# Earlier signals for halves of banks, and scans, bias copies and a split at other steps, in a three-layer block kernel

### What is the reference?

```python
def rglru_mixer(xa, ga, ...):
    ...
    _, h = lax.associative_scan(combine, (a, u), axis=1)
    return h.astype(xa.dtype) * jax.nn.gelu(ga)

def hybrid_layer(x, ...):
    h = rms_norm_2(x, norm_g[0])
    proj = h @ w_in
    ...
    y_a = rglru_mixer(lru_x, lru_g, conv_w, conv_b, lru_w_gates, lru_b_gates, lru_lambda)
    y_b = nsa_mixer(nsa_q, nsa_kv, nsa_gate, rel_table, cmp_pos, cmp_w1, cmp_w2)
    y_c = gla_mixer(gla_q, gla_k, gla_v, gla_og, gla_lr, gla_wa2, gla_ba, gla_norm)
    gates = jax.nn.sigmoid(merge_logit.reshape(B_, S_, N_BRANCH, D_))
    merged = (gates[:, :, 0] * (y_a @ w_branch[0])
              + gates[:, :, 1] * (y_b @ w_branch[1])
              + gates[:, :, 2] * (y_c @ w_branch[2]))
    x = x + rms_norm_2(merged @ w_out, norm_g[1])
    ...
```

### Which lines change?

In the three loops that fill a pair of halves, TensorE also counts up `closed` after block q = 1 of the second half. ScalarE's `tokens` waits for that before q = 0, and for the tile's `used` only before q = 2. In `gla_branch` `tokens` also comes ahead of the next high part. In `lru_branch` the scans move from steps 14 to 17 to steps 16 to 19, the multiplications from 16 to 17, the highs from 18 to 19 and the lows from 19 to 20. In `nsa_front` the loads of the bias rows begin at step 2 and their copies at step 4 (before: 0 and 1). `split_source` is gone: the split of the sum is done in the last steps of `gla_branch`, two steps behind the sum.

```diff
@@ first_mixer, nsa_front and gla_branch: TensorE, in dense() @@
+                if half == 1 and q == 1:
+                    mm.then_inc(c.closed.sem, 1)
@@ first_mixer (gla_branch and the "v" tiles of nsa_front alike): ScalarE, in tokens() @@
-            w.wait_used(act, t0 + d)
+            act.wait_ge(c.closed.sem, cb + pairs.index(d - 1) + 1)
             for q in range(TT):
+                if q == 2:
+                    w.wait_used(act, t0 + d)
@@ lru_branch: GpSimd @@
-            if 16 <= d < 20:
-                for k in (2 * d - 32, 2 * d - 31):
+            if 17 <= d < 21:
+                for k in (2 * d - 34, 2 * d - 33):
@@ lru_branch: ScalarE @@
-            if 18 <= d < 22:
-                high(2 * d - 36)
-                high(2 * d - 35)
+            if 19 <= d < 23:
+                high(2 * d - 38)
+                high(2 * d - 37)
@@ lru_branch: VectorE @@
-            if 14 <= d < 18:
-                scan(2 * d - 28)
-                scan(2 * d - 27)
-            if 19 <= d < 23:
-                low(2 * d - 38)
-                low(2 * d - 37)
+            if 16 <= d < 20:
+                scan(2 * d - 32)
+                scan(2 * d - 31)
+            if 20 <= d < 24:
+                low(2 * d - 40)
+                low(2 * d - 39)
@@ nsa_front: SyncE @@
-            if d < 8:
-                for h in (2 * d, 2 * d + 1):
+            if 2 <= d < 10:
+                for h in (2 * d - 4, 2 * d - 3):
@@ nsa_front: VectorE @@
-            if 1 <= d < 9:
-                block_bias(2 * d - 2)
-                block_bias(2 * d - 1)
+            if 4 <= d < 12:
+                block_bias(2 * d - 8)
+                block_bias(2 * d - 7)
@@ gla_branch: ScalarE @@
         for d in range(len(GLA_TILES)):
+            if d - 1 in range(first["og"], first["m"]) and GLA_TILES[d - 1][2] == 1:
+                tokens(d - 1)
             w.high_to(act, t0 + d + 2)
...
-            if d - 1 in range(first["og"], first["m"]) and GLA_TILES[d - 1][2] == 1:
-                tokens(d - 1)
...
+                if n >= 2:
+                    sum_high(n - 2)
+        sum_high(KD - 2)
+        sum_high(KD - 1)
@@ gla_branch: VectorE @@
             if kind in ("p", "b"):
                 gated(d - 1)
+            if kind == "b" and n >= 2:
+                sum_low(n - 2)
...
+        sum_low(KD - 2)
+        sum_low(KD - 1)
@@ second_block @@
-            sb = c.s_low.n
-            c.on.scalar(lambda act: act.wait_ge(c.merged_done.sem, c.merged_done.n))
-            split_source(c, merged, c.h_hi, c.h_lo)
+            sb = c.s_low.n - KD
```

More of the change, by code:

```diff
@@ L683, in ffn @@
     return scratch[1]
[L686 to L702, removed]
 def plan_merge(w, w_in, i):
@@ L1039, in first_mixer @@
     t0 = w.take(N_TILES + KD)
-    fb, kb = c.chunk_out.n, c.token_out.n
+    fb, kb, cb = c.chunk_out.n, c.token_out.n, c.closed.n
     sum_on, turn_on, root_on, columns_on, invert_on, done = finish_norm(c, acc, True)
@@ L1046, in first_mixer @@
     pairs = [d for d, tile in enumerate(TILES) if tile[0] not in BY_FEATURE and tile[2] == 0]
+    c.closed.n += len(pairs)
     unit_at = {d: u for u, d in enumerate(UNIT_AT)}
@@ L2131, in nsa_front @@
     features = [d for d, tile in enumerate(FRONT_TILES) if tile[0] in ("kv", "k", "q")]
+    cb = c.closed.n
+    c.closed.n += 2
     HID, OUT, SCORE, TURN = 2, 4, 2, 6
@@ L2298, in tokens @@
             kind, i, half = FRONT_TILES[d]
-            w.wait_used(act, t0 + d)
+            if kind == "v":
+                act.wait_ge(c.closed.sem, cb + i + 1)
             for q in range(TT):
+                if q == (0 if kind == "gate" else 2):
+                    w.wait_used(act, t0 + d)
                 if kind == "gate":
@@ L2923, in _, with sum_high @@
     def _(act):
+        def sum_high(n):
+            act.wait_ge(*c.merged_done.at(KD + n + 1))
+            act.activation(c.h_hi[:, n, :], merged[:, n, :], ACT.Copy).then_inc(c.s_high.sem, 1)
         def tokens(d):
             kind, i, half = GLA_TILES[d]
-            w.wait_used(act, t0 + d)
+            act.wait_ge(c.closed.sem, cb + pairs.index(d - 1) + 1)
             dst = m.og if kind == "og" else m.v
             for q in range(TT):
+                if q == 2:
+                    w.wait_used(act, t0 + d)
                 act.activation(dst[:, q, i * 2 * P:(i + 1) * 2 * P], ps[:, q // 2, (q % 2) * 2 * P:(q % 2 + 1) * 2 * P],
@@ L3018, in low, with sum_low @@
             dve.tensor_tensor(m.p_lo[:, k, :], y[:, k, :], m.p_hi[:, k, :].bitcast(F32), ALU.subtract).then_inc(c.s_low.sem, 1)
+        def sum_low(n):
+            dve.wait_ge(c.s_high.sem, hb + 2 * KD + n + 1)
+            dve.tensor_tensor(c.h_lo[:, n, :], merged[:, n, :], c.h_hi[:, n, :].bitcast(F32), ALU.subtract).then_inc(c.s_low.sem, 1)
         def gated(d):
@@ L3124, in gla_branch @@
         x.n += KD
-    for x in (c.up_out, c.merged_done, c.s_high, c.s_low):
+    for x in (c.up_out, c.merged_done):
         x.n += 2 * KD
+    for x in (c.s_high, c.s_low):
+        x.n += 3 * KD
     for name, total in GLA_SEMS.items():
```

### What does the profiler show before the change?

One profiled execution on the slowest core, in us unless ns is written; L12 is line 12 of the kernel. 1 busy time (PEld: TensorE's weight loads), 2 busy tenths in 40 slices (PEclk: granted clock), 3 DMA queues, 4 the chain that ended last, 5 costly groups with the idle time before them and its releaser, 6 DMA issues.

```text
span 3520.7 us, 41655 instructions
## 1 busy us (share of the span) xinstructions
PE 3384.7 (96%) x16998; PEld 2740.3 (78%) x16998; DVE 1215.5 (35%) x2069; ACT 1245.6 (35%) x1890; POOL 1381.7 (39%) x612
## 2 busy tenths in 40 slices
PE   7999999999999999999999999889999999999998
PEld 5888786888888888787888887778666796778886
DVE  4220565332203220755422117631455333432201
ACT  3222444433214221544523234311455442343322
POOL 5444421354445444421544455632111341334442
PEclk9999999999999999999999999989999999999999
DMA  6332321233333332311233223354232421223321
GB/s 124 96 96 98 89 61 43 72 92 100 97 96 96 96 96 91 89 55 43 73 105 99 96 86 97 87 119 108 66 86 67 136 72 43 74 76 97 101 96 54
DMA packets 474506, 305.02 MB, mean 87 GB/s; under 512 B 78328, under 2 KB 447256, under 8 KB 474316
## 3 DMA queue, kind: packets, MB, share of 16 engines
q1 hardware_dynamic: 463256, 302.31, 29.9%
q10 hardware_dynamic: 11060, 0.04, 0.2%
HBM read 295.67 MB, written 6.64 MB: 86 GB/s over the span
## 4 chain that ended last, share of the span: by engine, by line
PE 83%; DVE 9%; ACT 3%; issue 2%; DVEq 1%; ACTq 1%; SPq 1%; DMA 0%; POOL 0%; POOLq 0%
PE ps L495 36%; PE ps L513 16%; PE ps L1121 4%; PE ps L2829 4%; PE ps L2813 3%; PE ps L2231 2%; PE ps L1316 2%; DVE h_lo L384 2%; PE ps L2553 2%; PE ps L1113 1%; PE ps L1201 1%; PE ps L1919 1%; PE ps L2575 1%; DVE neg L2630 1%; PE ps L2885 1%
## 5 line engine op out<-in xcount | busy, mean ns | idle before, releaser
L179 POOL TENSOR_TENSOR w_lo<-w_raw,w_hi 128x1024 fp32r<-128x1024 f32 x518 | 1278.1, 2470 | 2078.8 <-ACT w_hi L171 2078.5
L171 ACT ACTIVATE w_hi<-w_raw 128x1024 fp32r<-128x1024 f32 x518 | 544.0, 1054 | 1091.5 <-PE ps L513 443.8
L495 PE MATMUL ps<-h_hi,w_hi 128*128 128x512 f32 x1952 | 772.3, 396 | 27.4 <-DVE h_lo L384 17.7
L495 PE MATMUL ps<-h_lo,w_hi 128*128 128x512 f32 x1952 | 762.0, 390 | 0.0
L495 PE MATMUL ps<-h_hi,w_lo 128*128 128x512 f32 x1952 | 761.7, 390 | 0.0
L495 PEld LDWEIGHTS ps<-h_hi,w_hi 128*128 128x128 f32 x1952 | 367.6, 188 | 116.9 <-DVE h_lo L384 14.9
L495 PEld LDWEIGHTS ps<-h_lo,w_hi 128*128 128x128 f32 x1952 | 367.9, 188 | 78.6 <-issue 4.0
L495 PEld LDWEIGHTS ps<-h_hi,w_lo 128*128 128x128 f32 x1952 | 367.6, 188 | 77.1
L513 PE MATMUL ps<-a_lo,w_hi 128*128 128x512 f32 x800 | 311.6, 389 | 0.0
L513 PE MATMUL ps<-a_hi,w_hi 128*128 128x512 f32 x800 | 311.6, 389 | 0.0
L513 PE MATMUL ps<-a_hi,w_lo 128*128 128x512 f32 x800 | 311.6, 389 | 0.0
(11 more groups left out here) (482 smaller groups left out, 5263.5 us busy)
## 6 DMA issues: line engine op xcount, KB each, us to landing
w_raw<-in_w_in_dram SPq DMA_DIRECT2D x128, 512.0 KB, 3.8
w_raw<-in_ffn_w_gate_dram SPq DMA_DIRECT2D x88, 512.0 KB, 3.8
w_raw<-in_ffn_w_up_dram SPq DMA_DIRECT2D x88, 512.0 KB, 3.7
w_raw<-in_ffn_w_down_dram SPq DMA_DIRECT2D x88, 512.0 KB, 3.4
w_raw<-in_w_ffn_in_dram SPq DMA_DIRECT2D x44, 512.0 KB, 3.7
w_raw<-in_w_out_dram SPq DMA_DIRECT2D x24, 512.0 KB, 3.4
w_raw<-in_w_ffn_out_dram SPq DMA_DIRECT2D x22, 512.0 KB, 3.2
w_raw<-in_w_branch_dram SPq DMA_DIRECT2D x16, 512.0 KB, 3.5
```

Of the source, the lines that this page charges most:

```text
L171: act.activation(self.hi[:, s, :, :], self.raw[:, s, :, :], ACT.Copy).then_inc(self.halved[s], 1)
L179: pool.tensor_tensor(self.lo[:, s, :, :], self.raw[:, s, :, :], self.hi[:, s, :, :].bitcast(F32), ALU.subtract)\
L495: mm = pe.matmul(out, w, (c.h_hi, c.h_lo)[low][:, k, :], start=(k == 0 and i == 0), stop=(k == KD - 1 and i == 2))
```

### How long did it take before?

| what | value |
|---|---|
| time, median of 3 (lowest to highest) | 3519.44 us (3519.24 to 3524.3) |
| the profiled execution: its time, its span | 3522.48 us, 3520.7 us |
| TensorE busy | 3384.7 us (96%) |
| VectorE, ScalarE, GpSimd busy | 1215.5, 1245.6, 1381.7 us |
| mean granted TensorE clock | 0.985 |
| TensorE waits for ScalarE's `gv` in the third mixer (L2813, L2829) | 3.1 us in 3, 1.0 us in 1 |
| TensorE waits for `z` (L1121) and `mo` (L1316) in the two first mixers | 1.5 us in 2, 1.9 us in 2 |
| TensorE waits for `v_slc` (L2214) | 2.0 us in 1 |
| TensorE waits for `lru_ga` (L495) | 3.4 us in 2 |
| a product by feature in `lru_branch` (L495 x24) | 5.5 us |
| GpSimd, two multiplications of scanned rows (L1883), from 2218.90 | 3.57 us |

### What was expected?

TensorE, busy 96% of the span, was taken as the bound, so closed gaps were counted: 8 + 8 + 4.5 + 3 + 2.5 = 26 us, taking 3519.4 to 3493 us, range 3485 to 3503 us.

### Faster or slower?

The kernel now needs 0.68% less time.

The changed kernel takes 3498.05 us (median of 6 runs, 3495.91 to 3501.49); the kernel before took 3522.44 us in 6 runs (3519.24 to 3527.02). The ratio is 0.9932, with a 95% interval of 0.9922 to 0.9942: 24 us less. The profiled executions differ by the same amount, 3520.7 us before and 3496.4 us after, so their stages can be set against each other.

What follows compares the result with a forecast made beforehand.

Steps and rivals of the forecast that it cites:

- the third mixer: In the third mixer, waits of about 1 us per pair of halves for ScalarE's og and gv all go: 8 us.
- The front: In the front, VectorE's 9.7 us wait goes; gate products begin at about 2332.1 instead of 2339.99 us: 8 us.
- The same signal for `z` and `mo`: For z, mo and v_slc, the early signal takes about 4.5 of the 5.4 us of waits.
- The split of the sum: Ahead of the product with w_out, the one wait of 3.0 us goes entirely: 3 us.
- The recurrence: In the recurrence, waits are 5.8 us (merged) and 3.4 us (lru_ga); scans slow beside GpSimd, so only 2.5 us go.

### Why was the prediction nearly right, and where it was wrong?

The forecast was 26 us less, 3519.4 to 3493 us; 24.4 us were measured, 3522.44 to 3498.05 us. Most of the 5 us between 3493 and the measured median is the starting value, since the kernel before took 3 us more in these runs. The sum came out well because errors of its terms cancelled: three terms were too small by 2.1, 1.7 and 1.7 us, two too large by 3.7 and 4.5 us. That is luck.

**The main cause: in the third mixer ScalarE now empties a bank while TensorE fills the other.** It brought 10.1 of the 24.3 us between the profiled spans. The forecast gave 8 us for this, the eight waits of about 1 us for ScalarE's `og` and `gv`. The stage gained 10.1 us (261.13 to 251.04 us). With the early signal alone taken back in this mixer, the eight waits were there again, the stage took 260.95 us and the whole kernel 3509.18 us, 11 us more than the changed kernel; with the signal kept and only the place of that work put back behind the next high part, the stage took 250.92 us and the kernel 3497.98 us. So the signal is the cause. The term was 2 us too small since the idle time that a profile shows is not all that a gap costs: each of the eight gaps cost 10.1 / 8 = 1.26 us where 1.03 us were shown as a wait. In the chain of the kernel before, the first twelve products after such a gap took 1.67 us, those of a stretch without one 1.43 us. The clock has no part in it (a granted 1.00 from 2825 to 2935 us). What is lost is overlap: the profile shows a product as 0.28 us long, but the next one starts 0.12 us after it. At the gap the starts are 1.30 us apart (2824.42 and 2825.72 us), which is 1.18 us more than 0.12, though the profile calls only 1.02 us idle; the product after that starts 0.19 us on, which is 0.07 us more. Together 1.25 us are lost.

**The front: 8 us were forecast, 4.3 came.** The forecast said that VectorE would no longer stand behind bias copies, which held: the 9.7 us wait is gone (no run moved the copies alone). It said that the low part of the gate tile (the fifth weight tile of the front, of 48 columns) is the next limit, which held too: TensorE now waits 4.1 us for it. The step that failed is the last one, that the gate products begin 8 us earlier and all of that is kept. They do begin about 7 us earlier, counted from the product before the front (69.4 us in place of 76.7 us after its start), but they take 20.67 us in place of 17.68 us. TensorE comes out of the 4.1 us gap at half clock (0.50 granted, 1.2 GHz), whereas before the gap of 9.7 us lay one tile earlier and that tile paid for it: its products took 7.21 us, where a tile at full clock takes 5.5 us. The chain of the kernel before, and its windows with the granted clock:

```profile
2332.78 7.21 PE ps L2231 x24
```

```profile
2333.00:2336.00 3.00, 3.00 (x8) 2.33 (x9) 2.68 (x3) 0.92 (x1) 2.37 (x1) 0.51 1.10 333
2336.00:2340.00 4.00, 4.00 (x21) 3.29 (x19) 2.33 (x3) 0.13 (x1) 2.40 (x1) 1.00 1.11 324
2340.00:2345.00 5.00, 5.00 (x38) 5.00 (x37) 4.86 (x6) 1.06 (x1) 2.68 (x1) 0.78 1.17 282
2345.00:2350.00 5.00, 5.00 (x25) 5.00 (x25) 3.79 (x8) 0.00 (x0) 0.00 (x0) 0.50 0.65 161
```

There the clock was back when the gate products began, and fell during them. So the gap is 5.6 us shorter and that tile 1.7 us faster, but the gate tile is 3.0 us slower: 4.3 us. With the load of the gate tile moved ahead of the parameter loads, the wait was gone, the gate products took 17.42 us and the kernel 3491.63 us. The Trainium skill, page "TensorE: Matmul & The Clock Gate", section "HAM oscillation — how this bites in real kernels", describes matmuls that start at the slow clock after each wait for data; the trace agrees for this gap, with 0.88 granted across it and 0.50 behind it.

**The same signal for `z` and `mo` (the two first mixers) and `v_slc` (the first value tiles of the front): 4.5 us were forecast, nothing came.** The waits are 1.5, 1.9 and 2.0 us before and after. The step that failed is that a signal given earlier is taken earlier. ScalarE works through its list in order, and ahead of these pairs it stands in something else. For `v_slc` that is a high part whose slot the pair's own last tile frees; in a run with the pair emptied ahead of it, the wait was gone. For `mo` it is a table load for the sigmoid, behind work that waits for VectorE, as this timeline of ScalarE in the first of the two mixers shows (changed kernel; start us, us, ...):

```profile
656.17 0.22 ACT L1504 ACTIVATE m_sum<-m_sum 128x16 f32<-128x16 f32 x1 [0.63 <-DVE m_sum L1640]
656.29 0.67 ACT L1420 ACTIVATE y_hi<-ps,s_gain 128x512 fp32r<-128x512 f32 x1
656.99 1.28 ACT L1367 ACT_TABLE_LOAD   x1
658.28 1.57 ACT L1367 ACTIVATE mo<-ps,rcol 128x256 f32<-128x256 f32 x4
```

All four activations follow each other at 658.28 us, so that none of them ran while the second bank was being filled. For `z` ScalarE is later still: TensorE had finished the pair by 613.7 us, and ScalarE, behind other work that waits for VectorE and a table load up to 618.13 us, begins its four activations at 618.14 us. These two were read from the trace and not tried.

**The split of the sum: 3 us were forecast, 4.7 came.** The wait of 3.0 us is gone as forecast, since five of the sum's eight blocks are split while TensorE still works on the branch before, and VectorE has the low halves of the last three ready by 3051.15 us, 3.3 us into the product, without a wait of TensorE. The term was 1.7 us too small, by the clock again. These are windows of the kernel before, across and behind the gap, and one of the changed kernel at the same products (stretch, length, busy us of PE, PEld, DVE, ACT, POOL, granted clock, DMA share, GB/s):

```profile
3067.00:3070.20 3.20, 0.16 (x1) 0.03 (x1) 2.21 (x4) 1.49 (x3) 0.00 (x0) 0.94 0.00 0
3070.20:3075.00 4.80, 4.79 (x15) 3.87 (x16) 4.07 (x7) 4.67 (x8) 0.99 (x1) 0.69 0.01 3
```

```profile
3048.00:3053.00 5.00, 5.00 (x24) 4.14 (x23) 3.06 (x5) 2.53 (x3) 1.96 (x1) 1.00 0.00 0
```

Behind the gap TensorE ran 4.8 us at a mean of 0.69; without the gap it stays at 1.00, and the same 144 products take 32.64 us in place of 34.33 us (32.64 us too in the four further runs with the same code here). This is read from the traces, with no run of its own.

**The recurrence: 2.5 us were forecast, 4.2 came.** The forecast set two things against each other: steps that become free of scans, and scans that run slower beside GpSimd. The first held: the 3.4 us of waits for `lru_ga` are gone, since VectorE no longer has scans and the work that leads to them in the same steps. The second was priced too high, as the waits for `merged` did not grow: 4.7 us in the changed kernel and 4.7 to 5.6 us in four further runs with the same code here, against 5.8 us before; the long one of about 4 us stays. More scans are slow all the same: seven of eight take over 2 us, in place of four. VectorE's timeline in the changed kernel (start us, us, ...), and GpSimd's of that time:

```profile
2208.51 1.22 DVE L2014 TENSOR_TENSOR_SCAN lru_xc<-lru_r,lru_xa 128x512 f32<-128x512 f32 x1
...
2228.79 3.22 DVE L2014 TENSOR_TENSOR_SCAN lru_xc<-lru_r,lru_xa 128x512 f32<-128x512 f32 x1
2231.93 0.66 DVE L2032 TENSOR_TENSOR merged<-ps,rstd 128x512 f32<-128x512 f32 x1
```

```profile
2228.13 2.79 POOL L179 TENSOR_TENSOR w_lo<-w_raw,w_hi 128x1024 fp32r<-128x1024 f32 x1
2230.89 3.87 POOL L1869 TENSOR_TENSOR lru_xc<-lru_xc,lru_ga 128x512 f32<-128x512 f32 x2
```

A scan that takes 1.22 us with GpSimd still takes 3.22 us beside it. The forecast put such a scan down to GpSimd's multiplications, which the traces do not bear out: this one starts beside the subtraction for a weight's low part (2228.13 to 2230.92 us) and ends 1.1 us behind it, as do the other two of 3.3 us and the one of 3.21 us in the kernel before; the four scans that start beside multiplications take 2.15 to 2.16 us. The emptying of a bank at 2231.93 us still takes 0.66 us beside the multiplications. The Trainium skill, page "SBUF — State Buffer", section "SBUF: two separate sides", says that a VectorE operation with two inputs in SBUF and a GpSimd operation that reads SBUF exclude each other for a whole instruction; the trace agrees, as the scan reads two rows of SBUF and ends after the subtraction, and the emptying, which reads one row of SBUF and one of PSUM, is not slowed. No run took the scans back alone.

### What carries over to other kernels?

Before an earlier signal is worth anything, look at what the engine that is to take it does at that moment: in one mixer the signal brought 10 us, in three other places nothing, since ScalarE stood in other work (shown by a run for one of them, read from the trace for two). When one wait is removed, look for the next one in the rows (here a weight tile behind parameter loads), and ask whether the gap closes or only shrinks. Here a gap of 3.0 us that closed gave back its length and the slow clock behind it; one that shrank from 9.7 to 4.1 us still had the slow clock behind it.

### What was not expected of the hardware?

The eight gaps of about 1 us left TensorE at full clock (a granted 1.00 from 2825 to 2935 us of the kernel before) and cost 0.24 us beyond their length; those of 3.0 and 4.1 us were followed by products at a granted mean of 0.69 and 0.50. The gap of 2.0 us ahead of the second value tiles was followed by 0.50 in two executions (the kernel before and the changed one) and by 1.00 in three. During the narrow gate products (48 columns) the clock fell to 0.50 while TensorE was busy without a break: in the kernel before (1.00 from 2340 to 2342 us, 0.50 from 2343 us on) and with the gate tile's load moved ahead (1.00 from 2325.0 to 2327.5 us, 0.50 from 2328 us on).
